# Order of the products inside a half, and 256-column groups with two sums, in two transformer blocks on one core

## The chip, the cores and the metric

The kernel runs on one core of one Trainium2 chip. The metric is the device time of one execution in microseconds (us); a profile of one execution goes with it. Engines are named as in the profile: PE is TensorE, DVE is VectorE, ACT is ScalarE, POOL is GpSimd, SP is SyncE. The chip's matmul takes a stationary operand of 128 by 128 and streams up to 512 columns against it into PSUM, whose eight banks of 512 floats per partition take the sums.

## The reference

Two blocks work on one sequence of 256 tokens and 2048 channels in float32. The first is a hybrid of attention and a state-space mixer with a convolutional feed-forward part; the second, which most of the change touches, is

```
h = rmsnorm(x, ln_mix);  proj = h @ w_in                  # 2048 -> 3904 columns
y_na  = neighbourhood_attention(q_na, k_na, v_na, rpb)    # 8 heads of 128
y_mla = latent_attention(c_q, c_kv, k_rope, ...)          # 8 heads, 128 + 64 rotary
x = x + concat(rmsnorm(y_na), rmsnorm(y_mla)) @ w_out
h = rmsnorm(x, ln_mem)
x = x + memory_attention(h, rmsnorm(mem), w_xq, w_xk, w_xv, w_xo)   # 4 heads of 512
h = rmsnorm(x, ln_ffn)
x = x + (silu(h @ w_gate) * (h @ w_up)) @ w_down          # 5632 wide
return rmsnorm(x, final_norm)
```

All weight products are done to nearly full float32 precision out of products in a shorter format (below).

## The kernel before, in words

**The stream.** All weights stand in one list of tiles, in the order in which PE uses them; a tile is 128 x 2048 floats and has two *halves* of 1024 columns, so 442 tiles or 884 halves. SP loads tiles into a ring of four (`raw`). For each half ACT writes the rounded high part (`w_hi`, L546), POOL the rest (`w_lo = raw - w_hi`, L523), each into a ring of four slots; PE multiplies, and its last matmul of the half counts up `half_used`, on which ACT waits before it fills the slot again (half n waits for half n-4). The activations are split likewise into `a_hi` and `a_lo`, which stand side by side in `a_both`. A product is w_hi times a_hi plus w_hi times a_lo plus w_lo times a_hi.

**Three forms of a half on PE.** Each half streams 6144 columns. `half_T` (L1235, L1237, L1239): eight weight blocks of 128 x 128, for each block three matmuls of 256 columns that sum into one place. `half_two` (L1252, L1254): for each of the eight blocks one matmul of 512 columns (a_hi and a_lo side by side, into two sums that fill a bank) and one of 256 columns (w_lo times a_hi onto the first sum). `half_N` (L1273, L1275, L1277): activations stationary, twelve matmuls of 512 columns. In all three PE waits for the low part (`wait_half`, semaphore `lo_ready`) before the first matmul of the half. `half_two` serves the feed-forward parts (`up`, `gu` from its third group on, and `down`), with DVE adding the two sums; the second block's projections (`win2`, `wa2` and `wb2` for w_out, `xq`, `xo`) are `half_T`, but for those that need tokens on partitions.

**Groups and PSUM.** A group is 512 output columns; outside `half_two` its sums fill two banks, and group number G uses bank pair G mod 2. Before the first matmul of a group PE waits until group G-2 has been evacuated (`evac[G % 2] >= G // 2`); DVE evacuates, and each evacuation counts `evac` up:

```
pe.wait_ge(evac[G % 2], G // 2)                                                  # mix_half, win2_half, half_of
dve.tensor_tensor(dst, acc(G)[:, 0:n, :], over_chunks(row, n), ALU.mult)         # out_rows, L2049
link(dve.tensor_tensor(t, src, over_chunks(row, 4), ALU.mult))                   # residual_row, L2525
dve.tensor_tensor(res_quad(q), res_quad(q), t, ALU.add).then_inc(signal, 1)      # residual_row, L2527
```

A group of `win2`, `xq` or `xo` has 8 halves, one of `wa2` or `wb2` has 4.

**Order around the change.** No scheduler stands behind the program: each engine's instructions are written out in order. In the second block's two attentions (units u = 8 to 23, one head each), PE does scores(u+1), some halves, the transposes of unit u, more halves, and the values of unit u-1; the table `BESIDE2` says which halves stand in which of 32 places (two per unit), and DVE and ACT have side jobs by the same places. In place 20 (unit 18) PE does halves 5 and 6 of `wa2`, in place 21 half 7; DVE evacuates group 0 of `wa2` in place 20, after the softmax work of unit 19. The cross attention works the same way on four heads beside the halves of `xq` and the first of `xo`. Near the end of `xo` ACT first fills the ring up to half 25, then prepares the next norm (gains and squares of the finished residual quads, `square2`), which DVE sums (`add_up`, L2018).

Of the kernel before, what the change touches and what calls it, by code (L numbers as in the profile page):

```python
# [53 lines left out]
for _name, _n in STREAM:  # L54
# [7 lines left out]
          ("wc", 2), ("wq", 1), ("krot", 1), ("wk", 5), ("uq", 3), ("rot", 1), ("ukv", 4), ("wa2", 4),  # L62
          ("wb2", 4), ("xq", 4), ("xo", 4), ("gu", 22), ("down2", 2)]
# [81 lines left out]
def win2_group(g):  # L145

    return G0["wc"] + g if g < 2 else G0["wq"] if g == 2 else G0["wk"] + g - 3
# [39 lines left out]
def block_program(nc, stream, ada, xT, memT, vecs, consts, onehot, relb, rpb_dram, fin_row, out, rel_small,  # L187
                  rel_dram, k_dram, v_dram):
    ctx = ExitStack()
    with ctx:  # L190
# [181 lines left out]

        def acc(G):

            return ps[:, 2 * (G % 2):2 * (G % 2) + 2, :].rearrange("p b (c t) -> p (b c) t", t=S)

# [157 lines left out]
        def _(act):  # L534
# [295 lines left out]
            def residual_ready(name):  # L830

                def wait(q):
                    if name in ("down", "down2") and q >= 2:
                        act.wait_ge(evac_b, 2 * (name == "down2") + q - 1)
                    else:
                        G = G0[name] + q
                        act.wait_ge(evac[G % 2], G // 2 + 1)
                return wait
# [245 lines left out]
            def xo_high(q, src):  # L1084

                act.wait_ge(half_used, hx + 26 + 2 * q)
                act.copy(a_hi[:, 4 * q:4 * q + 4, :], src).then_inc(ah_ready, 1)

            for x in range(4):
# [4 lines left out]
                his(h0 + 5, 1)  # L1094
                if x == 2:
                    act.wait_ge(o_evac, 2)
                    xo_high(0, qx_r[:, 0:4, :])
                his(h0 + 6, 2)
                copies_x(u)
                if x == 2:  # L1100
                    xo_high(1, qx_r[:, 4:8, :])
                his(h0 + 8, 1)
# [24 lines left out]
            his(ho + 26, 4)  # L1127
            operand("lnffn", 0, 0, ho + 26)
            his(ho + 30, 2)
            operand("lnffn", 1, 4, ho + 28)  # L1130
            ffn_gain(2)
            his(hg, 2)
            operand("lnffn", 2, 8, ho + 30)
# [89 lines left out]
        def _(pe):  # L1223
# [4 lines left out]
            def half_T(h, out4, c0, first, last, chunks=4, inc=True):  # L1228

                for k in range(2):  # L1230
                    for f in range(chunks):
                        w = slice(k * 512 + f * P, k * 512 + (f + 1) * P)
                        o = out4[:, f, :]

# [4 lines left out]
                        mm = pe.matmul(o, w_lo[:, h % SLOTS, w], a_hi[:, c0 + k, :], start=False,  # L1239
# [3 lines left out]
            def half_two(h, g, c0, first, last, chunks_ready=None, turned=0):  # L1243

                for k in range(2):
                    if chunks_ready is not None:
                        pe.wait_ge(fl_ready, chunks_ready + k)
                    for f in range(4):
                        w = slice(k * 512 + f * P, k * 512 + (f + 1) * P)
                        o = acc_two(g + turned)[:, f]  # L1250
# [6 lines left out]

            def group_two(name, g, i=None):
# [4 lines left out]
                for s in range(8):  # L1263
                    wait_half(h0 + s, i, 16)
                    half_two(h0 + s, g, 2 * s, s == 0, s == 7, turned=int(name == "gu"))

            def half_N(h, out2, c0, first, last, width=512):

                for k in range(2):
                    for t in range(2):  # L1270
                        w = slice(k * 512, k * 512 + width)
                        a = slice(t * P, (t + 1) * P)
                        pe.matmul(out2[:, t, 0:width], a_hi[:, c0 + k, a], w_hi[:, h % SLOTS, w],  # L1273
                                  start=first and k == 0, stop=False, skip_group_check=True)
                        pe.matmul(out2[:, t, 0:width], a_lo[:, c0 + k, a], w_hi[:, h % SLOTS, w],  # L1275
                                  start=False, stop=False, skip_group_check=True)
                        mm = pe.matmul(out2[:, t, 0:width], a_hi[:, c0 + k, a], w_lo[:, h % SLOTS, w],  # L1277
# [6 lines left out]
            def group(kind, G, h0, al=None, i=None, chunks=4):  # L1284
# [3 lines left out]
                for s in range(8):  # L1288
                    wait_half(h0 + s, i, 16)
                    if al is not None and s % 2 == 0:  # L1290
                        al_quad(al + s // 2 + 1)
                    if kind == "T":
                        half_T(h0 + s, acc(G), 2 * s, s == 0, s == 7, chunks)
                    else:
                        half_N(h0 + s, acc_tok(G), 2 * s, s == 0, s == 7)
# [16 lines left out]
            def half_of(kind, name, n, per=8, c0=0, al=None):  # L1312
# [5 lines left out]
                wait_half(h)  # L1318
# [279 lines left out]
            for n in range(8):  # L1598
                wait_half(H0["up"] + n)
                half_two(H0["up"] + n, 0, 2 * n, n == 0, n == 7, 2 * n + 1)  # L1600
# [1393 lines left out]
```

## Time and profile before

| | us |
|---|---|
| median of 3 runs (lowest to highest) | 2717.41 (2711.27 to 2717.7) |
| the profiled execution | 2716.96 |
| its span, first to last instruction | 2714.9 |
| PE busy (x16754 matmuls) | 2659.4 |
| POOL busy (x889) | 2200.0 |
| ACT busy (x1496) | 1254.6 |
| DVE busy (x1340) | 1149.3 |

Matmuls overlap in the array, so a row's duration is longer than the step from one start to the next; here steps are read from starts in the timeline. A duration in a row of the timeline is in us, one in a group of lines in ns. "idle before <- who" names what ended an engine's idle time. PEclk is the granted share of TensorE's full clock of 2.4 GHz.

### The profile page before, as it was taken

To read this page: it belongs to the slowest core of one execution; us is meant where nothing else is said; L and a number is where in the kernel's file an instruction comes from. 1 tells how busy PE (TensorE), PEld (TensorE's weight loads), DVE (VectorE), ACT (ScalarE), POOL (GpSimd) and SP (SyncE) were. 2 spreads that over 40 slices of the span, in tenths; PEclk is the share of its full clock that TensorE was granted. 3 is DMA by queue.
4 is the path that set the end of the run, shared out by engine and by line. 5 is a ranking of instruction groups with operands and counts; after the bars stand their busy time and mean duration, and the time that the engine had idled before them with its cause. 6 is when DMAs were issued, how large, how long until landed. Compare 5 with 4: busy or idle time off the path is not lost.

```text
span 2714.9 us, 43086 instructions
## 1 busy us (share of the span) xinstructions
PE 2659.4 (98%) x16754; PEld 2387.5 (88%) x16754; DVE 1149.3 (42%) x1340; ACT 1254.6 (46%) x1496; POOL 2200.0 (81%) x889
## 2 busy tenths in 40 slices
PE   8999999998999999999999999999999999999998
PEld 8989998897888888888899888999998888888886
DVE  6777657774655554423354145611211111112233
ACT  5444444545444444444654444533544444445444
POOL 7877865786998988898888755867878888889997
PEclk9999999999999999999999999999999999999999
DMA  9998976674665655455455533534455555555553
GB/s 379 393 394 311 397 298 242 241 257 162 230 235 228 235 229 189 172 198 186 170 186 194 183 141 119 218 140 156 173 189 186 186 186 185 186 185 193 188 199 126
DMA packets 101765, 588.02 MB, mean 217 GB/s; under 512 B 11240, under 2 KB 13416, under 8 KB 45200
## 3 DMA queue, kind: packets, MB, share of 16 engines
q1 hardware_dynamic: 93600, 570.07, 56.6%
q10 hardware_dynamic: 8048, 16.26, 1.7%
q8 instruction: 88, 1.44, 0.2%
q14 instruction: 29, 0.24, 0.0%
HBM read 579.98 MB, written 8.40 MB: 217 GB/s over the span
## 4 chain that ended last, share of the span: by engine, by line
POOL 39%; PE 35%; issue 24%; POOLq 1%; DVE 0%; ACT 0%; DVEq 0%; ACTq 0%
POOL w_lo L523 39%; PE ps L1252 11%; PE ps L1254 6%; PE ps L1275 3%; PE ps L1277 3%; PE ps L1273 3%; PE ps L1235 3%; PE ps L1239 3%; PE ps L1237 3%; PE ps L1860 1%; PE ps L1835 1%; POOLq L522 0%; POOLq L526 0%; PE ps L1900 0%; PE ps L1342 0%
## 5 line engine op out<-in xcount | busy, mean ns | idle before, releaser
L523 POOL TENSOR_TENSOR w_lo<-raw,w_hi 128x1024 fp32r<-128x1024 f32 x884 | 2199.6, 2502 | 496.9 <-ACT w_hi L546 494.5
L546 ACT CAST w_hi<-raw 128x1024 fp32r<-128x1024 f32 x884 | 923.6, 1050 | 1156.5 <-PE ps L1254 599.4
L1252 PE MATMUL ps<-a_both,w_hi 128*128 128x512 f32 x3392 | 1199.8, 399 | 11.5 <-DVE a_both L2437 5.9
L1254 PE MATMUL ps<-a_both,w_lo 128*128 128x256 f32 x3392 | 952.7, 281 | 0.0
L1252 PEld LDWEIGHTS ps<-a_both,w_hi 128*128 128x128 f32 x3392 | 638.0, 188 | 172.1 <-issue 8.4
L1235 PE MATMUL ps<-a_both,w_hi 128*128 128x256 f32 x2384 | 686.0, 288 | 11.5 <-POOL w_lo L523 3.9
L1239 PE MATMUL ps<-a_both,w_lo 128*128 128x256 f32 x2384 | 675.4, 283 | 0.0
L1237 PE MATMUL ps<-a_both,w_hi 128*128 128x256 f32 x2384 | 675.4, 283 | 0.0
L1254 PEld LDWEIGHTS ps<-a_both,w_lo 128*128 128x128 f32 x3392 | 641.4, 189 | 0.0
L1235 PEld LDWEIGHTS ps<-a_both,w_hi 128*128 128x128 f32 x2384 | 458.3, 192 | 18.5 <-issue 5.6
L1237 PEld LDWEIGHTS ps<-a_both,w_hi 128*128 128x128 f32 x2384 | 458.3, 192 | 0.7
L1239 PEld LDWEIGHTS ps<-a_both,w_lo 128*128 128x128 f32 x2384 | 458.0, 192 | 0.0
L2453 DVE TENSOR_TENSOR ps<-ps,work 128x1024 f32<-128x1024 f32 x42 | 51.8, 1232 | 516.3 <-ACT work L910 516.3
L2121 DVE TENSOR_TENSOR a_both<-arena,a_both 128x1024 fp32r<-128x1024 f32 x44 | 109.6, 2492 | 319.9 <-ACT a_both L884 319.9
L1273 PE MATMUL ps<-w_hi,a_both 128*128 128x512 f32 x600 | 237.5, 396 | 1.7 <-DVE arena L2049 1.7
L1277 PE MATMUL ps<-w_lo,a_both 128*128 128x512 f32 x600 | 234.4, 391 | 0.0
L1275 PE MATMUL ps<-w_hi,a_both 128*128 128x512 f32 x600 | 234.2, 390 | 0.0
L1950 DVE SCALAR_TENSOR_TENSOR ps<-arena,small,ps 128x1024 f32<-128x1024 f32 x114 | 146.8, 1287 | 68.3 <-DMA arena<-ada 60.7
L1273 PEld LDWEIGHTS ps<-w_hi,a_both 128*128 128x128 f32 x600 | 113.1, 188 | 25.6 <-DVE arena L2049 1.9
L1277 PEld LDWEIGHTS ps<-w_lo,a_both 128*128 128x128 f32 x600 | 113.0, 188 | 23.7
L1275 PEld LDWEIGHTS ps<-w_hi,a_both 128*128 128x128 f32 x600 | 113.1, 188 | 23.2
L2485 DVE SCALAR_TENSOR_TENSOR arena<-arena,small 128x1024 f32<-128x1024 f32 x32 | 80.5, 2534 | 31.3 <-DMA arena<-ada 30.9
(239 smaller groups left out, 1552.7 us busy)
## 6 DMA issues: line engine op xcount, KB each, us to landing
raw<-stream SPq DMA_DIRECT2D x440, 1024.0 KB, 4.8
arena<-ada SPq DMA_DIRECT2D x185, 512.0 KB, 6.4
work<-ada SPq DMA_DIRECT2D x7, 512.0 KB, 7.2
arena<-memT SPq DMA_DIRECT2D x4, 512.0 KB, 9.7
res<-xT SPq DMA_DIRECT2D x4, 512.0 KB, 12.5
v_spill<-arena ACTq DMA_DIRECT2D x4, 512.0 KB, 3.4
k_spill<-arena ACTq DMA_DIRECT2D x4, 512.0 KB, 7.4
rel_rows<-rel_row ACTq DMA_DIRECT2D x4, 512.0 KB
```

What stands on the lines that cost most here:

```text
L523: pool.tensor_tensor(w_lo[:, h % SLOTS], raw_half(h), w_hi[:, h % SLOTS].bitcast(F32), ALU.subtract).then_inc(lo_ready, 1)
L546: act.copy(w_hi[:, base % 4], raw[:, tile_slot, (base % 2) * HALF:(base % 2 + 1) * HALF]).then_inc(hi_ready, 1)
L1235: pe.matmul(o, w_hi[:, h % SLOTS, w], a_hi[:, c0 + k, :], start=first and k == 0 and f % 2 == 0, stop=False, skip_group_check=True)
L1237: pe.matmul(o, w_hi[:, h % SLOTS, w], a_lo[:, c0 + k, :], start=False, stop=False, skip_group_check=True)
L1239: mm = pe.matmul(o, w_lo[:, h % SLOTS, w], a_hi[:, c0 + k, :], start=False, stop=last and k == 1, skip_group_check=True)
L1252: pe.matmul(o, w_hi[:, h % SLOTS, w], a_both[:, c0 + k], start=first and k == 0, stop=False, skip_group_check=True)
L1254: mm = pe.matmul(o[:, 0, :], w_lo[:, h % SLOTS, w], a_hi[:, c0 + k, :], start=False, stop=last and k == 1, skip_group_check=True)
L1273: pe.matmul(out2[:, t, 0:width], a_hi[:, c0 + k, a], w_hi[:, h % SLOTS, w], start=first and k == 0, stop=False, skip_group_check=True)
L1275: pe.matmul(out2[:, t, 0:width], a_lo[:, c0 + k, a], w_hi[:, h % SLOTS, w], start=False, stop=False, skip_group_check=True)
L1277: mm = pe.matmul(out2[:, t, 0:width], a_hi[:, c0 + k, a], w_lo[:, h % SLOTS, w], start=False, stop=last and k == 1, skip_group_check=True)
L1950: ins = dve.scalar_tensor_tensor(out=a, in0=ada_slot(n), scalar=ck, in1=old, op0=ALU.mult, op1=ALU.add)
L2121: dve.tensor_tensor(a_lo[:, a:a + 4, :], hidden[:, 4 * quad:4 * quad + 4, :], a_hi[:, a:a + 4, :].bitcast(F32), ALU.subtract).then_inc(hl_ ...
```

## The change

**High products first.** In all three forms PE now waits only for `hi_ready` before a half, does all products of w_hi, then waits for `lo_ready` and does all products of w_lo. In `half_two` that makes eight matmuls of 512 columns in a row and then eight of 256, where the two sizes took turns. (The first eight halves of `up`, now `half_chunks`, keep the old order.)

**Pairs.** Groups 2 to 5 of `win2`, 1 to 3 of `wa2`, 2 and 3 of `wb2`, and 1 to 3 of `xq` and of `xo` (32 + 12 + 8 + 24 + 24 = 100 halves) leave `half_T` for a two-part form with 256 output columns per group (`half_pair`): a half then holds four 128-row chunks of 256 columns, each group fills two banks as before, there are two groups where one was, each with half the halves, and PE's wait for group G-2 counts these smaller groups. The weights are laid out for it on the host (`_in_pairs`).

**Evacuation.** DVE evacuates a pair group with three instructions of 512 columns (`pair_rows`) or, onto the residual, two or four (`pair_residual`). The side jobs of DVE and ACT are put in order for the new groups: `wa2`'s evacuations stand in places 20, 21, 22, 24, 26, 28, 30 instead of 20, 22, 26, 30, and ACT overwrites `a_hi` later, as each half now reads four chunks.

```diff
+            def half_two(h, g, c0, first, last, i=None, step=0, turned=0):
...
+                wait_high(h, i, step)
+                for k in range(2):
+                    for f in range(4):
+                        pe.matmul(acc_two(g + turned)[:, f], w_hi[:, h % SLOTS, cols(k, f)], a_both[:, c0 + k],
+                                  start=first and k == 0, stop=False, skip_group_check=True)
+                wait_half(h, i, step)
+                for k in range(2):
+                    for f in range(4):
+                        mm = pe.matmul(acc_two(g + turned)[:, f, 0, :], w_lo[:, h % SLOTS, cols(k, f)],
+                                       a_hi[:, c0 + k, :], start=False, stop=last and k == 1, skip_group_check=True)
+                mm.then_inc(half_used, 1)
+
+            def half_pair(h, G, c0, first, last):
...
+                wait_high(h)
+                for k in range(4):
+                    for f in range(2):
+                        pe.matmul(acc_pair(G)[:, f], w_hi[:, h % SLOTS, cols(k, f)], a_both[:, c0 + k],
+                                  start=first and k == 0, stop=False, skip_group_check=True)
+                wait_half(h)
+                for k in range(4):
+                    for f in range(2):
+                        mm = pe.matmul(acc_pair(G)[:, f, 0, :], w_lo[:, h % SLOTS, cols(k, f)], a_hi[:, c0 + k, :],
+                                       start=False, stop=last and k == 3, skip_group_check=True)
+                mm.then_inc(half_used, 1)
+
+            def in_pairs(name, n, per, at=0):
+
+                g, s = n // per, n % per * 2 // per
+                G, h, step = pair_group(name, g, s), H0[name] + n, n % (per // 2)
+                if step == 0:
+                    pe.wait_ge(evac[G % 2], G // 2)
+                half_pair(h, G, at + 4 * step, step == 0, step == per // 2 - 1)
...
+            def pair_rows(dst, G, row, halves):
+
+                dve.wait_ge(half_used, halves)
+                hi, lo = acc_pair(G)[:, :, 0, :], acc_pair(G)[:, :, 1, :]
+                link(dve.tensor_tensor(dst, hi, over_chunks(row, 2), ALU.mult))
+                link(dve.tensor_tensor(lo, lo, over_chunks(row, 2), ALU.mult))
+                settle()
+                dve.tensor_tensor(dst, lo, dst, ALU.add).then_inc(evac[G % 2], 1)
+
+            def pair_residual(q, s, G, halves, row=None):
+
+                dve.wait_ge(half_used, halves)
+                hi, lo = acc_pair(G)[:, :, 0, :], acc_pair(G)[:, :, 1, :]
+                r = res[:, 4 * q + 2 * s:4 * q + 2 * s + 2, :]
+                if row is not None:
+                    link(dve.tensor_tensor(hi, hi, over_chunks(row, 2), ALU.mult))
+                    link(dve.tensor_tensor(lo, lo, over_chunks(row, 2), ALU.mult))
+                    settle()
+                link(dve.tensor_tensor(r, hi, r, ALU.add))
+                settle()
+                dve.tensor_tensor(r, lo, r, ALU.add).then_inc(evac[G % 2], 1)
+                dve.wait_ge(evac[G % 2], G // 2 + 1)
...
-                if i == 22:
-                    mix_out("wa2", 1, row_a)
-                if i == 26:
-                    mix_out("wa2", 2, row_a)
-                if i == 30:
-                    mix_out("wa2", 3, row_a)
+                if i in (21, 22, 24, 26, 28, 30):
+                    j = (21, 22, 24, 26, 28, 30).index(i)
+                    mix_pair("wa2", 1 + j // 2, j % 2, row_a)
...
-                act.wait_ge(half_used, hx + 26 + 2 * q)
+                act.wait_ge(half_used, hx + 29 + q)
```

On PE, in the loop over `gu`, a two-part half stood like this before (L1252 is the 512-column product of w_hi, L1254 the 256-column product of w_lo; in brackets the semaphores waited for):

```order
L1252 MATMUL ps<-a_both,w_hi 128x512 [waits lo_ready]
L1254 MATMUL ps<-a_both,w_lo 128x256
L1252 MATMUL ps<-a_both,w_hi 128x512
L1254 MATMUL ps<-a_both,w_lo 128x256
L1252 MATMUL ps<-a_both,w_hi 128x512
```

and stands like this now, two halves being shown (L1292 and L1297 are the same two products):

```order
L1292 MATMUL ps<-a_both,w_hi 128x512 [waits hi_ready]
L1292 MATMUL ps<-a_both,w_hi 128x512 x7
L1297 MATMUL ps<-a_both,w_lo 128x256 [waits lo_ready]
L1297 MATMUL ps<-a_both,w_lo 128x256 x7
```

The sixteen matmuls are the same; the wait for the low part moved from ahead of the first to ahead of the ninth.

On PE in unit 18, between half 5 of `wa2` (which ends with the first three rows) and half 6 (which begins with the fourth), before:

```order
L1235 MATMUL ps<-a_both,w_hi 128x256
L1237 MATMUL ps<-a_both,w_hi 128x256
L1239 MATMUL ps<-a_both,w_lo 128x256
L1235 MATMUL ps<-a_both,w_hi 128x256 [waits lo_ready]
L1237 MATMUL ps<-a_both,w_hi 128x256
```

and now, from the row sums of the first attention (L1411) over halves 5 and 6 to the transposes of unit 18 (L1591):

```order
L1411 MATMUL ps<-stage_v,ones 128x256 [waits r_ready,al_ready]
L1309 MATMUL ps<-a_both,w_hi 128x512 [waits hi_ready]
L1309 MATMUL ps<-a_both,w_hi 128x512 x7
L1314 MATMUL ps<-a_both,w_lo 128x256 [waits lo_ready]
L1314 MATMUL ps<-a_both,w_lo 128x256 x7
L1309 MATMUL ps<-a_both,w_hi 128x512 [waits hi_ready,evac0]
L1309 MATMUL ps<-a_both,w_hi 128x512 x7
L1314 MATMUL ps<-a_both,w_lo 128x256 [waits lo_ready]
L1314 MATMUL ps<-a_both,w_lo 128x256 x7
L1591 MATMUL ps<-con,work 128x128 [waits pt_copied,al_ready,p_ready,row_ready]
```

Half 6 begins a group now, the second after group 0 of `wa2`, and waits for that group's evacuation (`evac0`); before, half 8 was the first to do so.

On DVE, at the end of `xo`, before (L2109 is the residual of one whole group, L2018 the sum of the squares, L2028 the low part of the next operand):

```order
L2109 TENSOR_TENSOR res<-ps,res 128x1024 [waits half_used] x2
L2018 TENSOR_REDUCE stage_v<-work 128x256 [waits sq2_ready] x2
L2109 TENSOR_TENSOR res<-ps,res 128x1024 [waits half_used]
L2028 TENSOR_TENSOR a_both<-work,a_both 128x4x256 [waits ah_ready] x3
L2109 TENSOR_TENSOR res<-ps,res 128x1024 [waits half_used]
```

and now (L2210 is the whole group 0, L2147 and L2149 the two instructions of one pair group, L2096 the sum of the squares, L2106 the low part):

```order
L2210 TENSOR_TENSOR res<-ps,res 128x1024 [waits half_used]
L2147 TENSOR_TENSOR res<-ps,res 128x512 [waits half_used]
L2149 TENSOR_TENSOR res<-ps,res 128x512 [waits dve_step]
L2147 TENSOR_TENSOR res<-ps,res 128x512 [waits half_used,evac1]
L2149 TENSOR_TENSOR res<-ps,res 128x512 [waits dve_step]
L2096 TENSOR_REDUCE stage_v<-work 128x256 [waits sq2_ready,evac0]
L2096 TENSOR_REDUCE stage_v<-work 128x256 [waits sq2_ready]
L2147 TENSOR_TENSOR res<-ps,res 128x512 [waits half_used]
L2149 TENSOR_TENSOR res<-ps,res 128x512 [waits dve_step]
```

The first pair of the third group (the last two rows) still stands behind the two sums of squares, but it covers halves 16 to 19 of `xo` now, and half 24 on PE waits for it.

## Rows read from the trace of the kernel before

**Rows 1.** Page, part 1: busy us, share of span, number of instructions.
```profile
PE 2659.4 (98%) x16754; PEld 2387.5 (88%) x16754; DVE 1149.3 (42%) x1340; ACT 1254.6 (46%) x1496; POOL 2200.0 (81%) x889
```

**Rows 2.** Waits of PE: who for whom, us in total, times, longest.
```profile
PE ps L1252 <- DVE a_both L2437: 5.9, 1, 5.9
PE ps L1252 <- POOL w_lo L523: 5.6, 6, 1.8
PE ps L1235 <- POOL w_lo L523: 3.9, 6, 1.6
```

**Rows 3.** Page, part 5: count, then busy us and mean ns, idle before.
```profile
L1252 PE MATMUL ps<-a_both,w_hi 128*128 128x512 f32 x3392 | 1199.8, 399 | 11.5 <-DVE a_both L2437 5.9
L1235 PE MATMUL ps<-a_both,w_hi 128*128 128x256 f32 x2384 | 686.0, 288 | 11.5 <-POOL w_lo L523 3.9
```

**Rows 4.** Timeline of PE in up's loop: start us, duration us, matmul.
```profile
800.46 0.40 PE L1252 MATMUL ps<-a_both,w_hi 128*128 128x512 f32 x1
800.70 0.28 PE L1254 MATMUL ps<-a_both,w_lo 128*128 128x256 f32 x1
800.82 0.40 PE L1252 MATMUL ps<-a_both,w_hi 128*128 128x512 f32 x1
...
805.76 0.40 PE L1252 MATMUL ps<-a_both,w_hi 128*128 128x512 f32 x1
```

**Rows 5.** Timeline of PE in down2: first and last of 13 matmuls.
```profile
2559.71 0.39 PE L1273 MATMUL ps<-w_hi,a_both 128*128 128x512 f32 x1
...
2562.43 0.39 PE L1273 MATMUL ps<-w_hi,a_both 128*128 128x512 f32 x1
```

**Rows 6.** Timeline of PE in xo: first and last of 15 matmuls.
```profile
1909.73 0.28 PE L1237 MATMUL ps<-a_both,w_hi 128*128 128x256 f32 x1
...
1911.41 0.28 PE L1235 MATMUL ps<-a_both,w_hi 128*128 128x256 f32 x1
```

**Rows 7.** Windows, line L523 alone: stretch, length, POOL busy us (count), PEclk, DMA, GB/s.
```profile
650.00:1110.00 460.00, 414.80 (x165) 1.00 0.60 224
1150.00:1250.00 100.00, 93.46 (x37) 1.00 0.54 193
```

**Rows 8.** Timelines of PE and DVE, wa2 in units 18 and 19.
```profile
1650.63 0.28 PE L1235 MATMUL ps<-a_both,w_hi 128*128 128x256 f32 x1
...
1657.57 2.92 DVE L2527 TENSOR_TENSOR res<-res,arena 128x1024 f32<-128x1024 f32 x1
...
1660.55 0.38 PE L1235 MATMUL ps<-a_both,w_hi 128*128 128x256 f32 x1 [0.17 <-DVE res L2527]
...
1684.70 1.22 DVE L2527 TENSOR_TENSOR res<-res,arena 128x1024 f32<-128x1024 f32 x1
```

**Rows 9.** Windows, all engines, after a wait of PE: columns as the page names them.
```profile
628.00:635.00 7.00, 4.65 (x16) 3.99 (x17) 6.82 (x16) 3.85 (x8) 0.86 (x1) 0.56 0.46 169
```

**Rows 10.** Timelines of ACT, DVE and PE late in xo.
```profile
1932.90 1.05 ACT L546 CAST w_hi<-raw 128x1024 fp32r<-128x1024 f32 x1 [1.83 <-PE ps L1239]
...
1939.09 2.09 DVE L2018 TENSOR_REDUCE stage_v<-work 128x256 f32<-128x1024 f32 x1 [0.50 <-ACT work L566]
...
1938.41 0.28 PE L1235 MATMUL ps<-a_both,w_hi 128*128 128x256 f32 x1
```

**Rows 11.** Lines of DVE, 1380 to 1970 us: count, busy us, mean ns, idle.
```profile
L2525 DVE TENSOR_TENSOR arena<-ps,rstd 128x1024 f32<-128x1024 f32 x8 | 9.7, 1216 | 2.9 <-PE ps L1239 2.9
...
L2732 DVE TENSOR_TENSOR a_both<-ps,a_both 128x512 fp32r<-128x512 f32 x2 | 1.4, 692 | 12.5 <-ACT a_both L1110 11.5 <-ACT a_both L1112 1.0
```

**Rows 12.** Timelines of PE, ACT and DVE where xq ends.
```profile
1858.89 0.47 PE L1235 MATMUL ps<-a_both,w_hi 128*128 128x256 f32 x1
...
1859.28 1.01 ACT L1087 CAST a_both<-ps 128x1024 fp32r<-128x1024 f32 x1 [6.73 <-PE ps L1860]
...
1860.33 1.23 DVE L2028 TENSOR_TENSOR a_both<-ps,a_both 128x1024 fp32r<-128x1024 f32 x1 [7.16 <-ACT a_both L1087]
```

**Rows 13.** Timelines of DVE and PE in win2, at the rotation.
```profile
1452.63 1.23 DVE L2049 TENSOR_TENSOR arena<-ps,rstd 128x1024 f32<-128x1024 f32 x1 [9.13 <-PE ps L1239]
...
1453.91 0.38 PE L1235 MATMUL ps<-a_both,w_hi 128*128 128x256 f32 x1 [0.89 <-DVE arena L2049]
```

More of the change, by code:

```diff
@@ L145, in win2_group, with win2_pair, pair_group @@
 def win2_group(g):
-    return G0["wc"] + g if g < 2 else G0["wq"] if g == 2 else G0["wk"] + g - 3
+    return G0["wc"] + g if g < 2 else G0["wk"] + g
+def win2_pair(g, s):
+    return G0["wq"] + s if g == 2 else G0["wk"] + 2 * (g - 3) + s
+WHOLE = {"wa2": 1, "wb2": 2, "xq": 1, "xo": 1}
+def pair_group(name, g, s):
+    return G0[name] + WHOLE[name] + 2 * (g - WHOLE[name]) + s
 BESIDE2 = {**{_i: [H0["win2"] + 56 + _i] for _i in range(8)},
@@ L835, in wait @@
                     else:
-                        G = G0[name] + q
-                        act.wait_ge(evac[G % 2], G // 2 + 1)
+                        pair = name in WHOLE and q >= WHOLE[name]
+                        for G in [pair_group(name, q, s) for s in range(2)] if pair else [G0[name] + q]:
+                            act.wait_ge(evac[G % 2], G // 2 + 1)
                 return wait
@@ L1792, in mix_half @@
                 half_T(h, acc(G), c0 + 2 * s, s == 0, s == 3)
-            G = win2_group(5)
-            pe.wait_ge(evac[G % 2], G // 2 + 1)
+            for s in range(2):
+                G = win2_pair(5, s)
+                pe.wait_ge(evac[G % 2], G // 2 + 1)
             pe.wait_ge(tok_ready, 3)
@@ L1819, in xq_half @@
             def xq_half(n):
[L1821 removed]
+                if n < 8:
+                    half_of("T", "xq", n, al=al_before("lnmem"))
+                else:
+                    in_pairs("xq", n, 8)
             def xo_half(n):
[L1825 removed]
+                if n < 8:
+                    half_of("T", "xo", n, al=al_before("xo"))
+                else:
+                    in_pairs("xo", n, 8)
             def scores_x(u):
                 x = u - 24
[L1830 to L1831 removed]
+                for G in [G0["xq"]] if x == 0 else [pair_group("xq", x, s) for s in range(2)]:
+                    pe.wait_ge(evac[G % 2], G // 2 + 1)
                 pe.wait_ge(exp_done, u)
@@ L2716, in _ @@
                 u = 24 + x
-                out_rows(qx_r[:, 4 * x:4 * x + 4, :], G0["xq"] + x, row_c, hx + 8 * x + 8)
+                if x == 0:
+                    out_rows(qx_r[:, 0:4, :], G0["xq"], row_c, hx + 8)
+                else:
+                    for s in range(2):
+                        pair_rows(qx_r[:, 4 * x + 2 * s:4 * x + 2 * s + 2, :], pair_group("xq", x, s), row_c,
+                                  hx + 8 * x + 4 * s + 4)
                 dve.wait_ge(s_ready, u + 1)
@@ L2873, with _in_pairs @@
 DOWN_ORDER = [0, 2, 1, 3] + list(range(4, 44))
+def _in_pairs(w, first=0, last=None):
+    w = [w[:, 512 * g:512 * g + 512] for g in range(w.shape[1] // 512)]
+    last = len(w) if last is None else last
+    return np.concatenate([_tiles(c, 256, 8) if first <= g < last else _tiles(c) for g, c in enumerate(w)])
 def _down_tiles(w):
```

150 lines of the change are left out of this document (86 added, 64 removed).

## The prediction

> **What bounds the kernel now.** I read the shares of busy time first, then who waited for whom on PE, then PE's timeline start by start. PE is busy for 98% of the span, POOL for 81%, ACT and DVE for less than half [rows 1]: PE is the bound, and what the other engines do counts only where PE stands still for it. It hardly does. All waits of PE for a low part come to 5.6 + 3.9 = 9.5 us in twelve places [rows 2], the longest wait is 5.9 us, once, for the first operand of `up`. So the time is the number of halves of each form times what PE takes for one, and the timeline gives that. In `up`'s loop fifteen pairs of a 512-column and a 256-column matmul lie between 800.46 and 805.76 [rows 4]: 353.3 ns a pair, 8 x 353.3 = 2.827 us a half. Where twelve matmuls of 512 columns follow each other, in `down2`, they take 2.72 us [rows 5], 226.7 ns each. Where 256-column matmuls follow each other, in `xo`, fourteen take 1.68 us [rows 6], 120.0 ns each, and a half of 24 takes 2.880 us. One of 512 and one of 256 at these paces would be 346.7 ns, yet taking turns they need 353.3: the reader is to see in these rows that a change of size costs some nanoseconds a matmul, which the rows with one size don't show.
>
> **The order inside a two-part half.** L1252 ran 3392 times [rows 3], that is 424 halves, of which eight keep the old order: 416. Eight of 512 and eight of 256 in a row, at the paces of rows 5 and 6: 8 x 226.7 + 8 x 120.0 = 2.773 us. The trace before has no place where 512-column matmuls with changing w_hi blocks follow each other, so the price is bounded: at best the paces of rows 5 and 6, at worst the slowest step of each size in the mixture, 0.24 and 0.12 us [rows 4], which is 8 x 0.361 = 2.888 us with the 241 ns to which the first rounds. I take 2.773, as rows 5 and 6 are the nearest to a row of equal matmuls. Gain 416 x (2.827 - 2.773) = 22.2 us (bounds: gain 22.2, loss 25.5).
>
> In `half_T` and `half_N` all matmuls have one size before and after, so their order is worth nothing, from both sides.
>
> **The pairs.** 100 halves go from 2.880 to 2.773 us: 10.7 us (at the worst pace above a loss of 0.8).
>
> **The later wait for the low part.** PE may start a half 8 x 226.7 ns = 1.8 us before the low part is there. None of the twelve waits was longer than that [rows 2], so nearly all of the 9.5 us may go; some of it lies in the first 300 us, where the next tile may be late instead. I take 8 (bounds 0 and 9.5). POOL must keep the pace: an instruction takes 414.80 / 165 = 2.51 us in `up` and 93.46 / 37 = 2.53 us in `down` [rows 7], under 2.773, and the ring of four covers single long ones.
>
> **New waits at the smaller groups.** PE's wait for group G-2 reaches back half as far in time, which costs where DVE is busy with something else.
>
> *`wa2`, half 6.* Before, half 8 was the first to need group 0 of `wa2` evacuated, and even it waited: it starts at 1660.55, released by L2527 [rows 8]. Now half 6 needs the same event, and it started at 1650.63. DVE gets there only after the roots of the norm, the softmax of unit 19 and ACT's exponential, none of which the change brings forward. With PE still, POOL has nothing left to do in that stretch, and L2527 takes the 1.22 us it shows in a quiet place instead of 2.92 [rows 8]: 1660.5 - 1.7 - 1650.6 = 8.2 us (bounds: 0, if something of this moves, and 9.9). Behind the waiting half stand unit 18's transposes, half 7 and unit 17's values, and behind those ACT's copies and DVE's low parts: they all move by the same 8 us, and nothing of it is caught up, since PE has no slack.
>
> *`xo`, half 24.* It needs halves 16 to 19 evacuated, and DVE does this after both sums of squares, which wait for ACT, which first fills the ring up to half 25, for which half 21 must be done (1932.90). The second sum ends at 1939.09 + 2.09 = 1941.2 [rows 10]; two instructions of 512 columns at 0.69 us [rows 11] follow: 1942.6. Half 24 started at 1938.41 and would start some 0.2 earlier: 4.4 us.
>
> *`xq` to `xo`.* Half 0 of `xo` needs halves 24 to 27 of `xq`, whose evacuation stands on DVE behind the low part of head 2's output, which ends at 1860.33 + 1.23 = 1861.6 [rows 12]. Three instructions: 1863.7. Half 31 starts at 1858.89 and ends near 1861.8: 1.9 us.
>
> *`win2`, half 24.* It already waited 0.89 us for an evacuation of 1.23 [rows 13]; three instructions take 2.1: 0.9 us more.
>
> Elsewhere (the rest of `wa2`, `wb2`) DVE has the evacuation done 0 to 3 us before PE asks; four instructions of 0.69, 2.8 us, replace halves of 1.22 + 2.4. I count nothing, with 1 us in the range.
>
> *Clock.* After the wait of 5.9 us [rows 2] the granted clock is 0.56 on average over 628 to 635 us [rows 9]: of these 7 us some 6.2 are at the lower level of 1.2 GHz, and PE was at work for about 4 of them, at half speed, which costs 2 us. The two long waits above get 2 us each. The Trainium skill ("TensorE: Matmul & The Clock Gate", section "What's actually happening") says that the default state is the throttled one and that activity releases it; the row agrees (0.56 behind the wait, 1.00 in the loops). By that rule, too, a new wait is dearer than its length; without it the sum below would be 4 us lower.
>
> Sum of the costs: 8.2 + 4.4 + 1.9 + 0.9 + 4 = 19.4 us. In all: -22.2 - 10.7 - 8 + 19.4 = -21.5. The profiled execution took 2716.96 us, 0.4 under the median of the three runs, so 2695 us.
>
> **Rivals.**
>
> *The new waits are not there, or are covered:* -22.2 - 10.7 - 8 = -40.9, 2676 us. For it: DVE is idle more than half of the time [rows 1], and small shifts upstream can move the evacuations. Against it: half 8's wait in rows 8 is measured, and the event it waited for is the one that half 6 needs.
>
> *Order is worth nothing:* the 353.3 ns come from the two kinds of operand and not from the change of size. A half stays at 2.827, the pairs give 100 x 0.053 = 5.3: -5.3 - 8 + 19.4 = +6.1, 2723 us. For it: only one mixture is in the trace. Against it: rows 5 and 6.
>
> *Grouped matmuls are slower (the other side):* in the two-part halves PE takes the slow step of rows 4 for every matmul, 2.888 us a half: +25.5 + 0.8 - 8 + 19.4 = +37.7, 2755 us. It decides from the point where gains and costs cancel: 516 halves at x with 416 x 2.827 + 100 x 2.880 + 8 - 19.4 = 516 x, so x = 2.815 us, 352 ns a pair. For it: steps of 0.24 are there in rows 4, and before, a weight load for each small matmul could lie under a large one; now small ones follow each other. Against it: rows 6, where small ones have always followed each other at 120 ns.
>
> **Chances.** Forecast 0.52, waits covered 0.20, order worth nothing 0.16, slower 0.12. About 0.3%, 8 us, is what a measurement of this kernel can tell from no change. Faster by more than that is the forecast but for its upper edge, and the covered waits: 0.70. Within it falls nearly all of "order worth nothing" and that edge: 0.17. Slower: 0.13. The range goes from just under the covered waits to just over "order worth nothing", 2674 to 2727; the forecast's own range is 2684 to 2707 (the bounds on waits and clock).
>
> **What would show it.** In the timeline of the loops, steps of 227 ns between the eight large and 120 between the eight small ones, and 2.77 us from half to half in `up`, `down` and `gu`; 2.83 or more fells the first term. Waits of PE for POOL's w_lo gone. Four waits of PE for DVE: 8 us at `wa2` half 6 by the line of the residual add, 4 at `xo` half 24, 2 at the start of `xo`, 2 at `win2` half 24, the first two with a lower granted clock behind them. If the two long waits are missing, the time is near 2676; if other evacuations are late, above the forecast.

## The result, and the profile after

The changed kernel takes 2706.28 us (median of 9 runs, 2705.07 to 2709.79); the kernel before took 2717.70 in the runs beside it. The ratio is 0.9965, with a 95% interval of 0.995 to 0.998: faster, by 11.4 us in the medians and 9.5 by the ratio, where 22.4 were forecast. The profiled executions differ by 9.6 us (2716.96 and 2707.35), and it is these two that can be taken apart.

The page after, part 1, beside [rows 1]: PE is still the bound, with 800 fewer matmuls (100 halves with 16 in place of 24).

```profile
span 2705.4 us, 41596 instructions
PE 2640.4 (98%) x15954; PEld 2350.8 (87%) x15954; DVE 1176.3 (43%) x1414; ACT 1255.6 (46%) x1496; POOL 2192.4 (81%) x889
```

The waits of PE after (line, who is waited for, us in total, times, longest), beside [rows 2]. L1258 and L1265 are `half_T`, L1278 the eight early halves of `up`, L1309 the pairs.

```profile
PE ps L1309 <- DVE res L2628: 8.1, 1, 8.1
...
PE ps L1278 <- DVE a_both L2538: 5.9, 1, 5.9
PE ps L1309 <- DVE res L2149: 4.4, 2, 4.1
...
PE ps L1278 <- POOL w_lo L539: 1.9, 1, 1.9
...
PE ps L1309 <- DVE arena L2136: 1.7, 1, 1.7
...
PE ps L1258 <- DVE arena L2136: 1.5, 1, 1.5
...
PE ps L1265 <- POOL w_lo L539: 0.2, 1, 0.2
```

The reader is to see two things. The waits for the low part fell from 9.5 us in twelve places to 2.1 in two. And the four new waits are where they were forecast, at nearly their forecast size: 8.1 at `wa2` half 6 (released by L2628, the residual add), 4.1 at `xo` half 24 (L2149), 1.7 at `win2` half 24 and 1.5 at the first half of `xo` (both L2136, the last step of an evacuation of 256 columns).

So the waits don't explain the missing 11 us. The stretches do. Here the same stretches are cut out of both kernels, each from the first matmul of one form to the first of the next. First before, then after; columns: stretch, length, then busy time (and count) of PE, PEld, DVE, ACT, POOL, the granted clock, DMA share and GB/s.

```profile
630.35:1384.49 754.14, 748.53 (x4233) 648.15 (x4234) 339.55 (x427) 348.71 (x366) 666.07 (x263) 1.00 0.55 205
1384.49:1524.18 139.69, 138.37 (x1132) 137.05 (x1131) 59.55 (x69) 66.41 (x78) 119.50 (x49) 1.00 0.53 186
1621.86:2012.91 391.05, 390.52 (x3016) 375.35 (x3015) 137.34 (x163) 180.18 (x252) 280.91 (x112) 1.00 0.45 164
2012.91:2465.18 452.27, 452.27 (x2562) 392.10 (x2561) 56.78 (x61) 198.06 (x201) 383.10 (x161) 1.00 0.51 184
```

```profile
630.09:1371.89 741.80, 739.93 (x4232) 649.87 (x4233) 337.59 (x427) 349.18 (x366) 665.80 (x262) 1.00 0.56 208
1371.89:1508.74 136.85, 135.16 (x877) 123.50 (x875) 71.58 (x87) 66.60 (x78) 120.69 (x50) 1.00 0.54 190
1606.42:2008.80 402.38, 388.29 (x2472) 349.25 (x2471) 154.59 (x217) 180.27 (x252) 272.12 (x112) 0.99 0.44 159
2008.80:2455.74 446.94, 446.94 (x2563) 393.32 (x2562) 56.83 (x61) 198.35 (x201) 383.68 (x161) 1.00 0.52 186
```

- The fourth stretch is the loop of `gu`: 160 two-part halves, PE busy all the time in both kernels, nothing but the order changed. It went from 452.27 to 446.94, that is from 2.827 to **2.793 us** a half. The forecast said 2.773.
- The first is `up` and `down`, 256 halves in the new order: 12.3 us less. At the pace of the `gu` loop 256 x 0.034 = 8.7 of it are the order's and 3.6 are left for the waits for the low part that went (5.6 us before, 1.9 after). The order's share is an upper bound, since in parts of `down` the old order was quicker than in `gu` (shown below, with the experiment that takes turns again).
- The second is `win2` up to its 512-column part: 2.8 us less, 32 pairs at 2.880 - 2.793 = 0.087; the longer wait of half 24 (1.7 for 0.9) and the low-part waits that went cancel.
- The third goes from `wa2` to the first groups of `gu`: 11.3 us **more**, though 68 pairs save 5.9 there.
- What is ahead of 630 us gained 0.3; what lies between the second stretch and the third (97.68 us in both) and all that follows 2455 us gained nothing.

Why 2.793? The timeline of PE in `up`'s loop after (start, duration, operation; several alike are one row, with their number), beside [rows 4]:

```profile
801.30 2.00 PE L1292 MATMUL ps<-a_both,w_hi 128*128 128x512 f32 x8
803.14 1.12 PE L1297 MATMUL ps<-a_both,w_lo 128*128 128x256 f32 x8
804.09 2.00 PE L1292 MATMUL ps<-a_both,w_hi 128*128 128x512 f32 x8
...
809.68 2.00 PE L1292 MATMUL ps<-a_both,w_hi 128*128 128x512 f32 x8
```

The eight small matmuls take 804.09 - 803.14 = 0.95 us, 119 ns each, as in [rows 6]. The eight large ones take 1.84 us, 230 ns each, and not 226.7 as in [rows 5]. The same slow beginning stood in the trace before, at a place that I had not read: where `xk` (256 columns) ends and `xv` (512 columns) begins. Timeline of PE before:

```profile
108.36 0.28 PE L1239 MATMUL ps<-a_both,w_lo 128*128 128x256 f32 x1
108.47 0.40 PE L1273 MATMUL ps<-w_hi,a_both 128*128 128x512 f32 x1
108.71 0.40 PE L1275 MATMUL ps<-w_hi,a_both 128*128 128x512 f32 x1
108.94 0.39 PE L1277 MATMUL ps<-w_lo,a_both 128*128 128x512 f32 x1
109.17 0.40 PE L1273 MATMUL ps<-w_hi,a_both 128*128 128x512 f32 x1
109.41 0.39 PE L1275 MATMUL ps<-w_hi,a_both 128*128 128x512 f32 x1
109.64 0.39 PE L1277 MATMUL ps<-w_lo,a_both 128*128 128x512 f32 x1
```

From 108.47 to 109.64 are five steps in 1.17 us, some 233 ns each, where five in the middle of a run take 1.13: the first large matmuls behind small ones are slow. It doesn't lie in the operand that streams, since here that is the weights and in `up` the activations. A run of eight large matmuls pays this once, and the rows from which I took 226.7 lie in the middle of a long run. What makes the first ones slow, no run shows.

### The profile page after: what moved, and what is told of

The parts are those of the page before. It is cut to its first block, busy times and chain, and to the rows that moved or that the text cites. A ratio compares the mean times of both kernels' runs of the same rounds, so it can differ in the third digit from the quotient of the medians.

```text
span 2705.4 us, 41596 instructions
## 1 busy us (share of the span) xinstructions
PE 2640.4 (98%) x15954; PEld 2350.8 (87%) x15954; DVE 1176.3 (43%) x1414; ACT 1255.6 (46%) x1496; POOL 2192.4 (81%) x889
## 4 chain that ended last, share of the span: by engine, by line
PE 73%; POOL 14%; issue 10%; DVE 2%; ACT 1%; POOLq 0%; DVEq 0%; ACTq 0%
PE ps L1292 28%; PE ps L1297 15%; POOL w_lo L539 14%; PE ps L1309 6%; PE ps L1340 3%; PE ps L1342 3%; PE ps L1348 3%; PE ps L1314 3%; PE ps L1258 2%; PE ps L1265 2%; PE ps L1260 2%; PE ps L1938 1%; PE ps L1913 1%; PE ps L1604 0%; PE ps L1574 0%
## 5 line engine op out<-in xcount | busy, mean ns | idle before, releaser
L1292 PE MATMUL ps<-a_both,w_hi 128*128 128x512 f32 x3328 | 833.4, 392 | 0.0
L1292 PEld LDWEIGHTS ps<-a_both,w_hi 128*128 128x128 f32 x3328 | 598.5, 189 | 107.1
L1297 PEld LDWEIGHTS ps<-a_both,w_lo 128*128 128x128 f32 x3328 | 453.7, 190 | 33.1 <-POOL w_lo L539 0.8
L1297 PE MATMUL ps<-a_both,w_lo 128*128 128x256 f32 x3328 | 464.4, 282 | 0.0
L1258 PE MATMUL ps<-a_both,w_hi 128*128 128x256 f32 x1584 | 396.4, 288 | 9.0 <-issue 3.3
L1260 PE MATMUL ps<-a_both,w_hi 128*128 128x256 f32 x1584 | 389.4, 283 | 0.0
L1258 PEld LDWEIGHTS ps<-a_both,w_hi 128*128 128x128 f32 x1584 | 304.4, 192 | 12.5 <-issue 5.0
L1260 PEld LDWEIGHTS ps<-a_both,w_hi 128*128 128x128 f32 x1584 | 304.6, 192 | 0.5
L1265 PE MATMUL ps<-a_both,w_lo 128*128 128x256 f32 x1584 | 222.7, 283 | 0.2 <-POOL w_lo L539 0.2
L1309 PE MATMUL ps<-a_both,w_hi 128*128 128x512 f32 x800 | 206.9, 401 | 14.3 <-DVE res L2628 8.1
L1265 PEld LDWEIGHTS ps<-a_both,w_lo 128*128 128x128 f32 x1584 | 204.5, 192 | 0.4 <-POOL w_lo L539 0.4
L1309 PEld LDWEIGHTS ps<-a_both,w_hi 128*128 128x128 f32 x800 | 146.2, 191 | 43.6 <-DVE res L2628 8.3
L2028 DVE SCALAR_TENSOR_TENSOR ps<-arena,small,ps 128x1024 f32<-128x1024 f32 x114 | 146.8, 1287 | 69.4 <-DMA arena<-ada 61.7
L1348 PE MATMUL ps<-w_lo,a_both 128*128 128x512 f32 x600 | 161.1, 390 | 0.0
L1340 PEld LDWEIGHTS ps<-w_hi,a_both 128*128 128x128 f32 x600 | 113.4, 189 | 25.8 <-DVE arena L2127 1.9
```

Of the source, the lines that this page charges most:

```text
L1258: pe.matmul(o, w_hi[:, h % SLOTS, w], a_hi[:, c0 + k, :], start=first and k == 0 and f % 2 == 0, stop=False, skip_group_check=True)
L1260: pe.matmul(o, w_hi[:, h % SLOTS, w], a_lo[:, c0 + k, :], start=False, stop=False, skip_group_check=True)
L1265: mm = pe.matmul(out4[:, f, :], w_lo[:, h % SLOTS, cols(k, f)], a_hi[:, c0 + k, :], start=False, stop=last and k == 1, skip_group_check=True)
L1292: pe.matmul(acc_two(g + turned)[:, f], w_hi[:, h % SLOTS, cols(k, f)], a_both[:, c0 + k], start=first and k == 0, stop=False, skip_group_c ...
L1297: mm = pe.matmul(acc_two(g + turned)[:, f, 0, :], w_lo[:, h % SLOTS, cols(k, f)], a_hi[:, c0 + k, :], start=False, stop=last and k == 1, s ...
L1309: pe.matmul(acc_pair(G)[:, f], w_hi[:, h % SLOTS, cols(k, f)], a_both[:, c0 + k], start=first and k == 0, stop=False, skip_group_check=True)
```

## Experiments

All were timed beside the kernel before, whose medians were 2717.11 in the first four and 2717.76 in the others.

**The order alone.** The kernel before, with the new half functions and no pairs (one call of many; GROUPS, DVE and the packing of the weights stay as before):

```
-                    wait_half(h0 + s, i, 16)
-                    half_two(h0 + s, g, 2 * s, s == 0, s == 7, turned=int(name == "gu"))
+                    half_two(h0 + s, g, 2 * s, s == 0, s == 7, i, 16, int(name == "gu"))
...
```

> The kernel before with the new order inside each half (high products first, later wait for the low part) and no pairs. Theory A (the pairs' saving is eaten by their new waits, and the order gains less than forecast, because a half in the new order takes 2.793 us in the trace and not 2.773): 416 x (2.827 - 2.793) = 14.1, and about 8 from the later wait: 2717.7 - 22 = 2696 us (2693 to 2700), some 10 us less than the changed kernel. Rival B (the order gains what was forecast, and the missing 11 us are all in the pairs): 2717.7 - 22.2 - 8 = 2687 us. Rival C (the order itself brings nothing, the later wait and the pairs do it all): 2717.7 - 8 = 2710 us. In the trace, A: no wait of PE for DVE of 8 or 4 us in the output products of the second block.

Measured: 2696.18 us, ratio 0.9921 (0.990 to 0.9943). That is theory A, and 10 us under the changed kernel: the pairs as written **cost** 10 us. The stretch of `wa2` to `gu` without pairs:

```profile
1610.14:2000.13 389.99, 389.81 (x3016) 375.28 (x3015) 137.02 (x163) 180.21 (x252) 280.83 (x112) 1.00 0.46 165
```

389.99 us, PE busy for 389.81 of it, against 402.38 and 388.29 with them: matmuls saved, more than that lost in waiting and at the lower clock.

**Taking turns again.** The changed kernel with its pairs, in the old order of large and small, behind both waits (shortened; `half_pair` alike):

```
                 wait_high(h, i, step)
+                wait_half(h, i, step)
                 for k in range(2):
                     for f in range(4):
                         pe.matmul(o, w_hi[...], a_both[...])
+                        pe.matmul(o[:, 0, :], w_lo[...], a_hi[...])
-                wait_half(h, i, step)
...
```

> The changed kernel, but in the 416 halves of the wide products and the 100 pairs large and small matmuls take turns again, behind both waits. Theory A (a change of size costs PE time, 16 changes in a half instead of 2): a half goes from 2.793 back to 2.827, 516 x 0.034 = 17.5 us, and of the waits for the low part the 5.6 us of the wide products come back: 2706.3 + 17.5 + 5.6 = 2729 us (2722 to 2732). Rival C (the order in itself brings nothing): only the waits come back, 2706.3 + 5.6 = 2712 us. Pairs at 353.3 ns in the timeline under A.

Measured: 2723.29 us (10 runs, 2716.11 to 2730.33), ratio 1.0027 (1.0009 to 1.0044). That is 17 us more than the changed kernel, for the turns and the early waits together, where A had 23; it lies inside A's range. The loop of `gu`, where no wait disturbs, is back at what it took before, 452.28 us (then the row of the waits for the low part):

```profile
2018.08:2470.36 452.28, 452.28 (x2563) 392.23 (x2562) 56.76 (x61) 198.08 (x201) 383.08 (x161) 1.00 0.51 184
PE ps L1292 <- POOL w_lo L539: 4.4, 5, 1.6
```

So rival C falls in `gu`: there the order in itself is worth 5.3 us. The whole kernel can't be reckoned from `gu`, however. The next experiment brings back the early waits alone and takes 2717.27 us, so the turns by themselves cost some 6 us in the medians. In the profiled executions it is 10.7 from the start of `up` on, and not the 516 x 0.034 = 17.5 of A. The timelines show why. Turns have two paces. First a place late in `down` in the kernel before, then one in `down` here, each at a granted clock of 1.00; between the two rows of each lie fifteen pairs of a large and a small matmul:

```profile
1359.87 0.39 PE L1252 MATMUL ps<-a_both,w_hi 128*128 128x512 f32 x1
...
1365.07 0.39 PE L1252 MATMUL ps<-a_both,w_hi 128*128 128x512 f32 x1
```

```profile
1199.76 0.40 PE L1292 MATMUL ps<-a_both,w_hi 128*128 128x512 f32 x1
...
1204.96 0.39 PE L1292 MATMUL ps<-a_both,w_hi 128*128 128x512 f32 x1
```

Fifteen pairs take 5.20 us in both, 346.7 ns a pair, where [rows 4] have 353.3: the price of the two sizes alone, 2.773 us a half, and less than the 2.793 of the new order. In the kernel before this pace holds from 1126 to 1144 us and, behind a wait for the low part, from 1307 to the end of `down` at 1384; here it holds in nearly all of `down`, from 1142 us, again behind such a wait. `gu` and all of `up` but its last 10 us have 353.3 in both kernels. The pace changes where something interrupts the turns, but what decides between the two is not shown: in the kernel before, the wait that ends at 1144 us brought the slow pace back. That the kernels with turns spread most from run to run (14 us, this one and the one before beside it) would fit, but only one execution of each has a trace.

**The early wait.** The changed kernel and its order, each half waiting for its low part at its start (in `half_T`, `half_two`, `half_pair` and `half_N`):

```
                 wait_high(h, i, step)
+                wait_half(h, i, step)
...
-                wait_half(h, i, step)
```

> The changed kernel, but every half waits for its low part before its first product; the order of the products stays new. Theory A (the later wait is worth what the waits of the kernel before added up to, 9.5 us, and with halves shorter by 34 ns somewhat more): 2706.3 + 9 = 2715 us (2712 to 2720). Rival D (POOL's lead of several halves hides the low part anyway, and the waits that went are made up for elsewhere): 2706 to 2709 us.

Measured: 2717.27 us (10 runs), ratio 1.0005 (0.9993 to 1.0016). The later wait is worth 11 us in the medians, rival D falls. In the profiled executions it is 7.6, most of it where the waits are:

```profile
631.20:1378.58 747.38, 742.64 (x4232) 651.81 (x4233) 339.50 (x427) 348.93 (x366) 667.24 (x263) 1.00 0.56 207
PE ps L1293 <- POOL w_lo L539: 4.4, 5, 1.7
```

5.6 us more in `up` and `down` (747.38 for 741.80), 1.2 in `win2`. In `gu` and behind it, nothing. Not all of the 5.6 is waiting: the waits for the low part are 4.7 us there for 1.9, and the first 7 us of `up` have a granted clock of 0.57 for 0.79, which makes some 1.5.

**Half as many changes of size.** Every other half takes its small products first (shortened):

```
+                low_first = h % 2 == 1
+                for low in ([True, False] if low_first else [False, True]):
+                    wait_half(h, i, step) if low else wait_high(h, i, step)
+                    ...   # the eight small products if low, or else the eight large ones
```

> The changed kernel, but every other half takes its small products first, so that runs of sixteen small and sixteen large matmuls follow each other over two halves, and the size changes half as often. Theory A (the 20 ns by which a half is over 8 x 226.7 + 8 x 120.0 are paid at each change from small to large, over the next five matmuls): a half at 2.783 on average, 516 x 0.010 = 5.2 us less, and up to 5 us back in waits for the low part of the halves that begin with it: 2701 to 2706 us, with steps of 227 ns from the sixth to the sixteenth large matmul. Rival E (the 20 ns are paid once in each half, at its waits or its new weights): a half at 2.793 as before, the slow steps in each half, 2706 to 2711 us.

Measured: 2709.26 us, ratio 0.9972 (0.9961 to 0.9984). By the time alone rival E would have it. The timeline decides otherwise. PE in `up`'s loop:

```profile
800.47 3.82 PE L1302 MATMUL ps<-a_both,w_hi 128*128 128x512 f32 x16
804.13 2.08 PE L1299 MATMUL ps<-a_both,w_lo 128*128 128x256 f32 x16
806.04 3.82 PE L1302 MATMUL ps<-a_both,w_hi 128*128 128x512 f32 x16
...
1140.94 1.22 PE L1299 MATMUL ps<-a_both,w_lo 128*128 128x256 f32 x8 [1.11 <-POOL w_lo L539]
```

Sixteen large matmuls take 3.66 us; sixteen at 226.7 would be 3.63. The excess is 0.03 us, and for eight of them it was 1.84 - 1.81 = 0.03: in the new order it is paid at each change from small to large, and not for each half or for each matmul. Two halves take 806.04 - 800.47 = 5.57, 2.785 each, and the `gu` loop goes from 446.94 to 445.36. What eats the gain is in the last row: in `down`, halves that begin with their low products wait for them, 4.3 us in three places.

**The wait at `wa2`.** Group 1 of `wa2` stays whole, so half 8 is again the first that needs group 0 evacuated:

```
-WHOLE = {"wa2": 1, "wb2": 2, "xq": 1, "xo": 1}
+WHOLE = {"wa2": 2, "wb2": 2, "xq": 1, "xo": 1}
...
-                if i in (21, 22, 24, 26, 28, 30):
+                if i == 22:
+                    mix_out("wa2", 1, row_a)
+                if i in (24, 26, 28, 30):
...
```

> The changed kernel with groups 0 and 1 of the output product wa2 kept whole (four halves stay in the form with 256 columns), so that half 6 no longer needs group 0 evacuated and half 8 is the first to, as in the kernel before. Theory A (the wait of half 6 costs its 8.3 us and a further 2 at the lower clock behind it): -8.3 + 0.4 (half 8 waits as before) - 2 + 4 x 0.087 = -9.6: 2697 us. Rival F (the wait costs its length alone): 2699 us. Rival G (DVE is late for the next group as well, and half 10 waits instead): 2703 to 2706 us. In the trace, A: the wait of 8.1 us for the line of the residual add is gone, and no row with a granted clock under 0.9 behind wa2's half 6.

Measured: 2698.45 us, ratio 0.9929 (0.9901 to 0.9957), 7.8 under the changed kernel where A had 9.6 and F 7.5; by the time the two can't be told apart. The windows (columns as above), first the changed kernel, then this one:

```profile
1635.00:1643.00 8.00, 0.20 (x2) 0.00 (x0) 6.56 (x14) 2.06 (x5) 2.34 (x1) 0.81 0.37 131
1643.00:1650.00 7.00, 6.67 (x28) 5.65 (x29) 2.96 (x5) 1.53 (x2) 0.00 (x0) 0.73 0.00 0
1933.30:1940.30 7.00, 6.99 (x30) 5.91 (x31) 1.38 (x2) 1.06 (x1) 3.45 (x2) 0.76 0.46 150
```

```profile
1635.00:1643.00 8.00, 7.99 (x62) 7.34 (x60) 6.56 (x14) 3.87 (x9) 3.83 (x2) 1.00 0.33 122
1643.00:1650.00 7.00, 6.84 (x34) 5.14 (x34) 5.81 (x8) 3.72 (x8) 3.80 (x2) 1.00 0.28 77
1924.00:1931.00 7.00, 7.00 (x23) 5.87 (x24) 1.20 (x2) 1.05 (x1) 2.60 (x2) 0.58 0.41 150
```

From the first two stretches the wait and the lower clock behind it are gone in the second fence: PE is busy for 7.99 of 8 us instead of 0.20, at a clock of 1.00. In the timelines PE is 9.2 us ahead behind `wa2` and 9.5 at half 24 of `xo`, as A has it. But 1.2 came back at the wait there. The third stretch of each fence lies behind that of `xo` half 24, 4.1 us long in both kernels: its clock is now 0.58 over 7 us, where the changed kernel has 0.76. A wait of the same length can cost a different time in lower clock.

**The wait at `xo`.** The evacuation of pair (2,0) moves into DVE's idle stretch:

```
             xo_pair(1, 1)
+            xo_pair(2, 0)
             for q in range(2):
                 add_up(K0["lnffn"] + q, part(q))
-            xo_pair(2, 0)
```

> The changed kernel with the evacuation of xo's pair (2,0) on DVE ahead of the two sums of squares, in a stretch in which DVE stands idle for 19 us. Theory A: the wait of 4.2 us at half 24 and 2 us of lower clock behind it go, 2706.3 - 6.2 = 2700 us. Rival F (its length alone): 2702 us. Rival G (the sums of squares, now later by 1.4 us, hold up the norm ahead of the gate product by as much or more): 2702 to 2706 us, with a longer wait at the start of gu.

Measured: 2700.78 us, ratio 0.994 (0.9922 to 0.9957), 5.5 less. DVE in `xo` now:

```profile
1919.15 0.69 DVE L2149 TENSOR_TENSOR res<-ps,res 128x512 f32<-128x512 f32 x1
1927.72 2.08 DVE L2096 TENSOR_REDUCE stage_v<-work 128x256 f32<-128x1024 f32 x1 [7.87 <-ACT work L582]
```

The evacuation ends at 1919.84, 9 us before half 24 asks. The stretch of `wa2` to `gu` fell by 5.9 us; 4.1 are the wait, and the 1.8 left over are what the lower clock behind it cost (7 us at 0.76 in place of 1.00 make 1.7). The sums wait for ACT in any case; rival G falls.

**All three waits.** Both edits, and `xq`'s pair (3,0) on DVE ahead of the low part of head 2 (its new place):

```
                 if x == 2:
+                    xq_pair(3, 0)
                     xo_low(x, x_out())
...
```

> The changed kernel with both edits (wa2's group 1 whole, xo's pair (2,0) earlier) and a third one: the evacuation of xq's pair (3,0) ahead of the low part of head 2's output. Theory A, the terms add up: -9.6 - 6.2 - 1.7 = -17.5: 2689 us, 7 us under the kernel with the order alone, which is what 92 pairs and 4 fewer halves in them are worth (96 x 0.087 = 8.4). Rival H (PE ahead at one place waits at the next, and only the longest wait counts): 2694 to 2697 us.

Measured: 2688.88 us, ratio 0.9895 (0.9867 to 0.9923): the terms add up, rival H falls. The stretch that had grown by 11.3 us is now 5.6 us shorter than before, with PE busy in nearly all of it:

```profile
1605.10:1990.57 385.47, 384.99 (x2506) 348.43 (x2503) 156.50 (x211) 180.21 (x252) 273.43 (x112) 1.00 0.46 166
```

**With the mirrored order where it fits.** The same kernel, with every other half mirrored in `up`, `gu` and the pairs, but not in `down`:

> The kernel with the three edits against waits, and with the mirrored order (every other half takes its small products first) in the loops of up and gu and in the pairs, not in down, where three of the waits for the low part came back. Theory A (a change from small to large costs 20 ns, wherever it stands): some 440 halves at 0.0095 less, 4.2 us: 2685 us, and no waits for the low part in up and gu. Rival I (waits for the low part eat it here too): 2688 to 2692 us.

Measured: 2686.32 us (2683.47 to 2687.70), ratio 0.9886 (0.9857 to 0.9914), the best of all: 31 us under the kernel before, 20 under the changed one. `up` with `down` and `gu` lost 1.6 us each; in the pairs the gain went into waits for the low part (1.2 us). The 2.6 us to the kernel ahead of it lie between A and I, and rest on four runs each.

## Why the prediction was wrong, point by point

It forecast 2695 us, and 2706.28 were measured. That this lies just inside the forecast's own 2684 to 2707 is luck: those bounds were for the waits and the clock, which came out, and not for the price that missed. The working, term by term, against the two profiled executions:

| term | forecast, us | measured, us |
| --- | --- | --- |
| order, 416 halves | -22.2 | 416 x (2.827 - 2.793) = -14.1 |
| pairs, 100 halves | -10.7 | 100 x (2.880 - 2.793) = -8.7 |
| later wait | -8 | -3.6 in `up` and `down`, about -1 after, -0.3 ahead |
| four waits | +15.4 | 7.9 + 4.1 + 1.5 + 0.8 = +14.3 |
| lower clock | +4 | 7 x (1 - 0.73) + 7 x (1 - 0.76) = +3.6 |
| sum | -21.5 | -9.8; the executions differ by 9.6 |

The first row goes by the pace of `gu`. Since the old order ran at the quick pace from 1126 to 1144 and from 1307 to 1384 us (some 33 halves, about 0.05 us each), the order's part is nearer -12.5, and what goes with the waits in `up` and `down` is larger by the same 1.6.

- **The step that failed is the price of a grouped half**, "8 x 226.7 + 8 x 120.0 ... = 2.773 us". I bounded it and took the lower end because it was nearest to rows of equal matmuls; but those rows lie in the middle of runs of one size, and a run of eight has a beginning. The change from small to large costs 20 ns net a half: over 516 halves 10.1 us, nearly the whole miss. That a half keeps one such change in the new order was left out. The mechanism behind the price holds only in part. Fewer changes of size did save time in `gu`, but the reading that turns cost 353.3 ns a pair came from one place in `up`; the same trace has them at 346.7 late in `down`, without any cost of changing, so a change of size alone doesn't explain the price, and what does stays open.
- **The later wait** was sized by the waits of before. Three of them, 3.2 us, lay in the first 300 us, where, as I had noted without taking it off, something else may be late. They went, but PE came to `up` only 0.3 us earlier: its waits there for DVE's `folded` sums rose from 3.9 to 5.3 us, and over 196 to 203 us the granted clock was 0.76 where it had been 1.00. Taking the later wait back costs 7.6 us in the profiled executions and 11 in the medians, not the 5 that it brought in the table. It isn't that POOL is late more often: that kernel's waits for the low part are 7.5 us in eleven places, those of the kernel before 9.5 in twelve. Of the 7.6 us some 1.5 are the lower clock where `up` begins, and with the 1.6 us from above the table has 6.5, so the profiled executions nearly agree; why the medians differ by 11 stays open.
- **The four waits and the clock** came out within 1.5 us together, the waits each at its place and by the releaser named. The residual add that ends the longest one (L2628) took 1.22 us, as the sum had it. The two edits that take the long ones away move the time by their length and a bit more, so the waits' part is shown by removal and not only read.
- **The rivals.** "Waits covered" fell with the waits' rows; "order worth nothing" fell by the `gu` loop, which takes 452.28 us with turns and 446.94 without; "grouped is slower" fell with 2.793, below its deciding point of 2.815 us.
- **A reading without weight in the sum.** The longest wait of PE before is 8.6 us, for a DMA (`PE ps L1355 <- DMA arena<-relb: 8.6, 1, 8.6`), and not the 5.9 of the prediction; it is there in both kernels (8.1 after).

Of the lower clock, the granted clock was 0.73 in the 7 us behind the wait at `wa2` and 0.76 behind that at `xo`; without the wait it is 1.00 in both places. The Trainium skill ("TensorE: Matmul & The Clock Gate", section "What's actually happening") has the throttled state as the default that activity releases; the runs agree.

## What to carry to other kernels

Read the price of a run of equal instructions at its beginning and not in its middle, read the price of a pattern at more than one place, as the same turns cost 353.3 ns in `up` and 346.7 late in `down`, and look in the old trace for the one place where the new pattern already occurs, however short: here six rows at the border of two stages. Smaller groups save matmuls only where the engine that evacuates them is free when the next group but one begins; each place where it is not can cost more than all pairs around it save (8.1 us against 12 pairs at 0.087), so choose group by group, and move the evacuation into an idle stretch first. When the bound engine waits for long, its time can be lost twice: the wait, and the lower clock behind it (seen here behind the waits of 4.1 and 8.1 us; behind the new ones of 1.5 and 1.7 the granted clock stayed at 1.00).

## What the runs showed of the hardware

- A matmul of 512 columns behind ones of 256 is slow for about five steps (some 233 ns, then 226.7), and the first two of 256 behind 512 are a little quick (0.95 us for eight instead of 0.96). In all some 20 ns for each way there and back, once in each half of the new order. It depends neither on which operand streams (`xv` streams the weights, `up` the activations) nor on the length of the run (0.03 us for eight and for sixteen).
- Turns of 512 and 256 columns have two paces at the same granted clock of 1.00, with the same instructions: 353.3 ns a pair in `up` and `gu`, 346.7 in parts of `down`, which is 2.827 or 2.773 us a half. The pace changes where a wait or other matmuls interrupt the turns, and not at every such place; what decides is not shown. The new order stands at 2.793 in `up`, `gu` and the pairs.
- The same wait of 4.1 us left a granted clock of 0.76 over the next 7 us in one kernel and of 0.58 in a kernel that differs from it only some 280 us earlier.
- What lies ahead of `up` shifts by some 2 us either way between kernels that are the same there: PE comes to `up` at 627.5 to 632.2 us.
